# Scatter pieces of the expert block in banks of their own, and expert weights read as 8 KB runs in another row order

### What does this kernel compute?

```python
def hier_moe(u, wg_r, bg_r, we_r, be_r, w_gate, w_up, w_down):
    ...
    combine = (grp_w[:, :, None] * in_w[:, None, :]).reshape(-1, N_EXPERTS).astype(u.dtype)
    out = jnp.zeros_like(t)
    for e in range(N_EXPERTS):
        h = jax.nn.silu(t @ w_gate[e]) * (t @ w_up[e])
        out = out + combine[:, e:e + 1] * (h @ w_down[e])
    return out.reshape(b, L, d)

def second_block(...):
    ...
    h = h + hier_moe(u2, ...)
    return rmsnorm(h, norm_final)[:, N_META:]
```

### What was edited?

Of the four scatter pieces, 0, 1 and 2 go to banks 5, 6 and 7 and piece 3 to bank 2, which the turned hidden values use as well. Pieces 0 to 2 stay where they were in TensorE's order; piece 3 moves behind the second U chunk, and its add on VectorE behind that of the others, to the first D chunk. A partition of a weight chunk now holds four neighbouring rows of gate or up (before, two pairs of rows 256 apart) or two neighbouring rows of down (before, two rows 128 apart), one run of 8 KB in memory in place of two of 4 KB. The gather and the turn of the hidden values take their columns in the order that goes with it.

```diff
+SCATTER = (5, 6, 7, 2)
             def expert_source(e, kind, half):
                 if kind == "D":
-                    return tiles(e_down[0][bass.ds(e, 1)], slice(half * 256, half * 256 + 256), slice(0, D))
-                w = (e_gate if kind == "G" else e_up)[0][bass.ds(e, 1)]
-
-                return w[:, half * 512:half * 512 + 512, :].rearrange("l (m p j) c -> p (l m) (j c)", m=2, p=P, j=2)
+                    w, rows, j = e_down[0][bass.ds(e, 1)], 256, 2
+                else:
+                    w, rows, j = (e_gate if kind == "G" else e_up)[0][bass.ds(e, 1)], 512, 4
+
+                return w[:, half * rows:half * rows + rows, :].rearrange("l (p j) c -> p l (j c)", p=P, j=j)
...
-            def moe_add(q):
-                for i in range(4):
-                    n = 4 * q + i
-                    need(dve, "bank_done", DEPTH, n + 1)
+            def moe_add(q, pieces):
+                for i in pieces:
+                    need(dve, "bank_done", DEPTH, 4 * q + i + 1)
                     V.tensor_tensor(hx[:, 2 * i:2 * i + 2, META:TM], hx[:, 2 * i:2 * i + 2, META:TM],
-                                    psum[5 + n % 3][:].rearrange("p (b t) -> p b t", b=2), ALU.add)\
+                                    psum[SCATTER[i]][:].rearrange("p (b t) -> p b t", b=2), ALU.add)\
                         .then_inc(sem["x2_ready"], 1)
...
                 if (kind, half) == ("U", 0) and e % 4 == 1 and e > 4:
-                    moe_add(e // 4 - 1)
+                    moe_add(e // 4 - 1, (0, 1, 2))
+                if (kind, half) == ("D", 0) and e % 4 == 0 and e > 3:
+                    moe_add(e // 4 - 1, (3,))
...
-                            of = x[:, s, 256 * (k // 2) + k % 2:256 * (k // 2) + 256:2]
+                            of = x[:, s, 512 * (k // 4) + k % 4:512 * (k // 4) + 512:4]
...
+                if e % 4 == 1 and e > 4:
+                    pe.wait_ge(sem["x2_ready"], 4 + e - 1)
                 for f in range(4):
-                    ins = nc.tensor.transpose(psum[2][:, f * P:f * P + P], m_hf[:, f * P:f * P + P], ident)
+                    ins = nc.tensor.transpose(psum[2][:, f * P:f * P + P],
+                                              m_hf[:, 256 * (f // 2) + f % 2:256 * (f // 2) + 256:2], ident)
...
-            def moe_scatter(q):
+            def moe_scatter(q, pieces):
...
-                for i in range(4):
-                    n = 4 * q + i
-                    if n >= 3:
-                        pe.wait_ge(sem["x2_ready"], 4 + n - 2)
+                for i in pieces:
+                    if i == 3:
+                        need(pe, "ff_lo", DEPTH, min(4 * q + 5, PASSES))
+                    elif q:
+                        pe.wait_ge(sem["x2_ready"], 4 + 4 * (q - 1) + i + 1)
+                    bank = psum[SCATTER[i]]
...
                     if e % 4 == 1 and e > 4:
-                        moe_scatter(e // 4 - 1)
+                        moe_scatter(e // 4 - 1, (0, 1, 2))
+                if (kind, half) == ("U", 1) and e % 4 == 1 and e > 4:
+                    moe_scatter(e // 4 - 1, (3,))
...
-            moe_scatter(4)
+            moe_scatter(4, (0, 1, 2, 3))
```

More of the change, by code:

```diff
@@ L569, in load_moe @@
                     moe_lower_done(sp, i - RAWS)
-                sp.dma_start(raw_m[i % RAWS].rearrange("p (t c) -> p t c", t=2), src)\
+                sp.dma_start(raw_m[i % RAWS].rearrange("p (t c) -> p t c", t=1), src)\
                     .then_inc(sem[moe_landed(i)], 16)
@@ L1971, in _ @@
             moe_out(4)
-            moe_add(4)
+            moe_add(4, (0, 1, 2, 3))
             scale_2(3, lambda k: hx[:, k, META:TM], Q_NOUT, fin_std, fin_r, lambda k: norm_f2[:, k, 0:T], T)
@@ L2502, in moe_scatter @@
                     need(pe, "turned", DEPTH, 4 + 3)
-                for i in range(4):
-                    n = 4 * q + i
-                    if n >= 3:
-                        pe.wait_ge(sem["x2_ready"], 4 + n - 2)
+                for i in pieces:
[4 more added lines that the diff above has]
+                    bank = psum[SCATTER[i]]
                     for b in range(2):
                         cs = slice((2 * i + b) * P, (2 * i + b) * P + P)
-                        mm(psum[5 + n % 3][:, b * T:b * T + T], o_h[:, cs], slots_t[:, q, :], start=b == 0, stop=False,
+                        mm(bank[:, b * T:b * T + T], o_h[:, cs], slots_t[:, q, :], start=b == 0, stop=False,
                            skip_group_check=True)
-                        ins = mm(psum[5 + n % 3][:, b * T:b * T + T], o_l[:, cs], slots_t[:, q, :], start=False,
-                                 stop=True, skip_group_check=True)
+                        ins = mm(bank[:, b * T:b * T + T], o_l[:, cs], slots_t[:, q, :], start=False, stop=True,
+                                 skip_group_check=True)
                     ins.then_inc(sem["bank_done"], 1)
```

### What did one profiled run look like?

How to read it: one execution, slowest core, us unless ns; L and a number is a source line. 1 busy time by engine, 2 the same in 40 slices (tenths; PEclk the granted TensorE clock), 3 DMA queues, 4 the chain that set the end, 5 groups by cost and what they waited for, 6 DMA issues and landing times.

```text
span 1830.1 us, 28785 instructions
## 1 busy us (share of the span) xinstructions
PE 1640.8 (90%) x11594; PEld 1524.2 (83%) x11594; DVE 1284.1 (70%) x1471; ACT 946.8 (52%) x980; POOL 735.8 (40%) x239
## 2 busy tenths in 40 slices
PE   3898999799997889999799996899987998898986
PEld 3887989799996879989799995798887877787875
DVE  7599565565556598574565557846985897978977
ACT  5536544444444637455444444454533675665754
POOL 0543436200000544436200000342343698988984
PEclk9999999899998989999899997899997999999998
DMA  6433534555554434535455553353343698988983
GB/s 191 138 116 116 162 116 161 150 184 183 184 183 130 138 93 139 161 117 168 147 183 191 174 190 97 107 155 116 121 156 116 251 350 302 353 302 304 346 299 112
DMA packets 225773, 329.56 MB, mean 180 GB/s; under 512 B 23936, under 2 KB 182528, under 8 KB 225664
## 3 DMA queue, kind: packets, MB, share of 16 engines
q1 hardware_dynamic: 225664, 328.06, 54.5%
HBM read 326.99 MB, written 1.05 MB: 179 GB/s over the span
## 4 chain that ended last, share of the span: by engine, by line
PE 51%; issue 17%; DVE 17%; POOL 13%; ACT 1%; DMA 1%; POOLq 0%; SPq 0%; DVEq 0%; ACTq 0%
PE bank L1981 16%; PE bank L1982 15%; PE bank L1983 15%; POOL w_lo L634 11%; DVE w_lo L1830 6%; DVE w_lo_m L1830 1%; POOL work L650 1%; PE bank L2330 1%; POOL work L658 1%; DMA w_raw<-in_w_in 1%; PE bank L2425 1%; DVE nf L1797 1%; DVE work L1736 1%; DVE work L1213 1%; DVE nf L1636 0%
## 5 line engine op out<-in xcount | busy, mean ns | idle before, releaser
L1981 PE MATMUL bank<-act_h,w_hi 128*128 128x256 f32 (+1 forms) x2176 | 628.9, 289 | 46.1 <-DVE act_l L1218 18.6
L1982 PE MATMUL bank<-act_l,w_hi 128*128 128x256 f32 (+1 forms) x2176 | 618.7, 284 | 0.0
L1983 PE MATMUL bank<-act_h,w_lo 128*128 128x256 f32 (+1 forms) x2176 | 618.0, 284 | 0.0
L634 POOL TENSOR_TENSOR w_lo<-w_raw,w_hi 128x2048 fp32r<-128x2048 f32 x71 | 331.9, 4675 | 420.4 <-ACT w_hi L715 249.1
L1981 PEld LDWEIGHTS bank<-act_h,w_hi 128*128 128x128 f32 x2176 | 417.5, 192 | 57.6 <-DVE act_l L1218 21.5
L1982 PEld LDWEIGHTS bank<-act_l,w_hi 128*128 128x128 f32 x2176 | 418.2, 192 | 0.5
L1983 PEld LDWEIGHTS bank<-act_h,w_lo 128*128 128x128 f32 x2176 | 416.9, 192 | 0.0
L1195 DVE TENSOR_TENSOR w_lo<-w_raw,w_hi 128x2048 fp32r<-128x2048 f32 x106 | 249.5, 2354 | 147.2 <-ACT w_hi L715 146.8
L715 ACT CAST w_hi<-w_raw 128x2048 fp32r<-128x2048 f32 x158 | 300.8, 1904 | 78.6 <-PE bank L1983 69.6
L1981 PE MATMUL bank<-y_h,w_hi 128*128 128x256 f32 x704 | 200.4, 285 | 5.2 <-DVE y_l L1543 2.9
L1982 PE MATMUL bank<-y_l,w_hi 128*128 128x256 f32 x704 | 198.0, 281 | 0.0
(11 more groups left out here) (434 smaller groups left out, 2921.6 us busy)
## 6 DMA issues: line engine op xcount, KB each, us to landing
w_raw<-in_w_in SPq DMA_DIRECT2D x88, 1024.0 KB, 5.5
w_raw<-in_ffn_up SPq DMA_DIRECT2D x48, 1024.0 KB, 5.1
w_raw<-in_e_gate SPq DMA_DIRECT2D x26, 1024.0 KB, 5.0
w_raw<-in_ffn_down SPq DMA_DIRECT2D x24, 1024.0 KB, 4.9
w_raw<-in_e_up SPq DMA_DIRECT2D x23, 1024.0 KB, 5.0
w_raw<-in_e_down SPq DMA_DIRECT2D x23, 1024.0 KB, 5.0
w_raw<-in_w_out SPq DMA_DIRECT2D x16, 1024.0 KB, 5.4
w_raw<-in_w_branch SPq DMA_DIRECT2D x12, 1024.0 KB, 5.0
```

Of the source, the lines that this page charges most:

```text
L634: nc.gpsimd.tensor_tensor(w_lo[c % RING][:], w_raw[c % RING][:], w_hi[c % RING][:].bitcast(F32), ALU.subtract).then_inc(sem[f"lo_ready{c % ...
L1981: mm(out, a_hi, b_hi, start=first, stop=False, skip_group_check=True)
L1982: mm(out, a_hi, b_lo, start=False, stop=False, skip_group_check=True)
L1983: return mm(out, a_lo, b_hi, start=False, stop=last, skip_group_check=True)
```

### How fast was the old version?

| what | value |
|---|---|
| time, median of 3 (lowest to highest) | 1824.28 us (1824.22 to 1829.27) |
| profiled execution, its own time | 1831.93 us |
| its span | 1830.1 us |
| PE busy | 1640.8 us (90%) |
| DVE busy | 1284.1 us (70%) |
| ACT busy | 946.8 us (52%) |
| POOL busy | 735.8 us (40%) |
| DMA, mean over the span | 180 GB/s |
| granted TensorE clock, mean | 0.953 |

### Faster or slower?

Run time went down by 1.0%.

The changed kernel takes 1808.46 us (median of 6, 1801.88 to 1814.03) against 1826.36 us for the kernel before (median of 6, 1823.64 to 1832.24). The ratio is 0.9896, with a 95% interval of 0.9868 to 0.9924: 19 us less, between 14 and 24. The forecast was 1808 us.

What follows compares the result with a forecast made beforehand. TensorE sets the pace in the expert passes, with a next floor of 72 us a group. A group of 74 us, from 78.2, saves about 4 us per scatter, times four, 16 us: 1808 us, range 1799 to 1819.

Steps and rivals of the forecast that it cites:

- the wait is one on a queue, not on an add: Scatter: TensorE waits 6.0 us, four times, because VectorE first finishes a split of 2.34 us, then makes the add.
- not all of the stall can be kept: Expert passes: at most 24 us go, but a group falls from 78.2 to 74 us only, 16 us over four scatters.
- the allowance of 2 us on top of the 72 us: Group of expert passes: adds and short waits of evenly loaded engines make it 74 us, above the floor of 72.
- a little clock: TensorE after each scatter stall: the clock dips, so a little time beyond the 24 us goes too; no size given.
- The floor of 72 us: Group of expert passes: the next limit, from 17.98 us per pass, 71.9 us for four.
- VectorE, GpSimd and DMA hold the rest at 72 us: Late in a group all three are full, so they set the next floor of 72 us.
- the 8 KB runs in memory matter nothing: Weight transfers: longer runs matter only if DMA is the next limit; given no gain.
- the stride of four in the gather is free: Gather: reading at a stride of four costs nothing; likewise the stride of two in the turn.
- 16 us from the scatters: Expert passes: about 4 us per scatter, times four; the fifth scatter, at the end, gains nothing to speak of.
- The way in which it could have ended on the other side: Expert passes: splits return the whole stall as lo-half waits, with clock dips; 1824 or up to 1828 us; slower 0.03.

### Why was the prediction right?

The main cause of the 19 us is that TensorE no longer waits for VectorE's adds in the middle of four scatters. Before, the four pieces of a scatter shared three PSUM banks in turn, and the fourth waited for the add of the first, which stood far back in VectorE's queue: 24.0 us, 6.0 us each time. After, that wait is gone, a group of four expert passes takes 72.4 us in place of 78.2, and the stretch from the first to the last product of hidden values 338.1 us in place of 361.2. With the banks and the moved piece alone, and the old row order, that stretch takes 338.2 us; with the row order alone it takes 361.7. So the whole gain of the expert passes is the scatter's.

**That the wait is one on a queue, not on an add: right.** The prediction said that the adds come late because VectorE is behind and first finishes a split of 2.34 us. In the 6.0 us of a stall there is more than that one: the rest of a split of 3.04 us, the lo half of the hidden values and then the split that it names. The adds are as late after the change: the first starts 7.6 us behind the scatter's first matmul (6.9 before). With a bank for each piece, but the fourth piece left in its old place, TensorE waited 11.8 us, 3.0 us at each scatter, for another operation of VectorE, the lo half of the hidden values that occupy the bank it shares. So banks of their own weren't enough: with them alone the passes took 350.2 us, and the rest of the gain came by moving the one piece whose bank another tile uses behind two more weight chunks. Whether the move would have been enough by itself was not tried; by the changed kernel's trace the moved piece would have waited an estimated 1.2 us for the first add, in three of four scatters, with the three banks taken in turn.

**That not all of the stall can be kept, since the floor is near: right, but too pessimistic in its size.** It expected 74 us for a group, 4 us less each, 16 us in all. It was 72.4 us, and 23.1 us over the expert passes. The mis-sized term is the allowance of 2 us on top of the 72 us. A stall costs more than its length: after each one TensorE worked 3.0 to 3.7 us at a granted clock of 0.50 (1.2 GHz), which is 1.5 to 1.8 us lost. A group's busy time shows the same: 72.2 us before, and 70.7 for the same work at full clock, measured with the splits of VectorE and GpSimd halved. So 6.0 us of wait and 1.5 us of clock could go in each group, 30 us in four, where the prediction had 24 us of wait and a little clock. Of the 7.5 us a group, 5.8 did go (78.2 to 72.4), and the other 1.7 went to the next limit: with the splits halved the group took 70.7 us. The clock's part came back whole, as it is at 1.00 in all three groups after; TensorE is still busy 71.0 to 71.5 us there, and the 0.3 to 0.8 us above 70.7 were not traced. The floor of 72 us that the prediction took from the kernel before was good to 0.4 us, and the 2 us that it put on top for adds and short waits did not come: VectorE was busy 68.5 of 78.2 us before and all the time after, and DMA had a share of 0.94 to 0.98 in place of 0.90.

**That VectorE, GpSimd and DMA hold the rest at 72 us: right in part.** VectorE is never idle in the three groups after, while TensorE idles 1.0 to 1.2 us in each. With the splits of VectorE and GpSimd halved, and the same bytes moved by DMA, a group fell by 1.7 us, to TensorE's 70.7. So the splits do hold the 72.4 us and DMA doesn't, but TensorE's own floor lies only 1.7 us below. The two engines do slow each other. VectorE's split of 1344 columns takes 1.55 us at its shortest and 3.05 us in the median of those of the raw buffers; GpSimd's of 704 columns takes 1.71 and 3.03 us. The Trainium skill (SBUF — State Buffer, "SBUF: two separate sides") says that the port pair that VectorE and GpSimd share is an exclusive lock, held for a whole instruction, where VectorE's operation has two inputs in SBUF and GpSimd's reads SBUF as well. The trace agrees: the two shortest times add up to 3.26 us, near the 3.03 to 3.05 us that either takes in the median, and the adds and the lo halves of hidden values, with an input in PSUM, keep their 0.68 us beside a busy GpSimd. With half of the columns VectorE's split kept its 0.86 us where GpSimd's started 0.05 us behind it, and GpSimd's took 1.62 us.

**That the 8 KB runs in memory matter nothing: right.** The transfers were given no gain. With them a chunk lands up to 0.7 us sooner in the median, and ScalarE waits 19.3 us for landings in one trace and 9.4 us in another, 20.2 and 19.5 us without. But TensorE waits for none of it, and the same group takes 72.7 us in both kernels.

**That the stride of four in the gather is free: wrong.** This is the step that failed. The gather reads its stationary operand (the one that is loaded into TensorE before a matmul) with a stride of four float32 in place of two. Its loads, at full clock, went from 196 to 313 ns, and the pair of matmuls on one operand from 0.35 to 0.47 us, some 22 times; the first eight pairs, at 1.2 GHz, took 0.64 us at either stride. So the way from the gather's start to the first product grew from 30.2 to 33.1 us. The Trainium skill (SBUF — State Buffer, "Door 1: The DMA port swizzle", in its note on cachelines) states that a read needs at least two hits in each 16-byte line to run at full bandwidth, and gives four float32 as the stride that is free. The trace agrees with the first: a stride of two float32 (two hits) costs 196 ns a load, near the 187 to 188 ns of the unstrided loads of tokens and hidden values in the expert products, and a stride of four (one hit) 313. It doesn't agree with the second: four is not free here. Nor is two always free: the transposes of the hidden values, now with a stride of two, went from 140 to 202 ns a load and from 272 to 283 ns a matmul, 80 of each, which is under 1 us in the matmuls, and no growth shows between first and last product.

**The sum.** 1808 us was forecast and 1808.5 measured, but the terms weren't those. Forecast: 16 us from the scatters. Measured by the traces: 23.1 us from them, less 2.9 for the gather, within 0.2 us of 20.0 from the gather on; by the times 14 to 24 us, and in a second set of runs, with the kernel before beside it, a ratio of 0.9890 (0.9875 to 0.9905). Two errors of opposite sign met, and 1808 us was counted from 1824.3 us for the kernel before, whose median beside the changed kernel was 1826.4. That the number came out within 0.5 us is luck. The first profile of the changed kernel, 27 us shorter than that of before, holds 7.4 us that lie ahead of the gather; a second profile of the same kernel had the gather start 5.7 us later than the first, so at most a part of them is the change's, and their cause stays open.

The way in which it could have ended on the other side, that the stall comes back as waits for lo halves of weights, didn't occur: those waits are 1.0 us (on GpSimd) and 2.5 us (on VectorE) over the expert passes.

### What carries over to other kernels?

A wait on a buffer costs what its reader's engine is behind, not what the reading takes: look where the read stands in that engine's queue, and give each piece a buffer that was emptied long ago, or let other work stand ahead of a write that would have to wait. Count with the stall what the clock loses after it: look at the granted clock in short windows behind the stall, as a mean over a group hides it. A layout that makes longer runs for DMA can have a price where the data are read in the new order; here nobody waited for what it eased, and the kernel without it is the faster, by 2.9 us in the traces and by 5.4 and 8.8 us in the medians.

### What did the runs show of the hardware that was not expected?

- After each stall of 6.0 us TensorE worked 3.0 to 3.7 us at a granted clock of 0.50, with matmuls 0.43 us apart in place of 0.23, and 72.2 us of its busy time in a group were 70.7 us of work. After one of 3.0 us, half as long, the clock was at 0.50 for 3 us of work too (mean 0.98 over the group, as less of the wait itself was at 0.50), and busy time was 72.0 us: the clock cost 1.3 us in place of 1.5.
- Loads of a stationary operand of 128 float32 columns: 196 ns at a stride of two elements, 313 ns at a stride of four, and the matmul of 512 columns behind them 573 ns in place of 454. At 1.2 GHz the stride made no difference (0.64 us a pair in both).
- 1 MB in 128 runs of 8 KB landed 0.1 to 0.7 us sooner in most medians than in 256 runs of 4 KB, but DMA moved no more: 352 GB/s and a DMA share of 0.98 to 0.99 in the same group of both.
- Two executions of the same kernel reached the gather 5.7 us apart (1402.7 and 1408.4 us); its cause stays open.
